# One far half turned by transfers, one weight split moved to VectorE, and a wait ahead of GpSimd's output-weight splits

## What was changed

Four edits. (1) In the last near chunk GpSimd waits for the sixth modulation sum (`late.summed`) before its first `out_w.split_lo`. (2) The hi part of the first near chunk's third weight block is made by VectorE; ScalarE makes that of later chunks at the end of the chunk before. (3) In far chunks the first half of the result is normalised for itself, turned in 32x32 blocks by VectorE, and its blocks are moved to their places by 16 transfers on SyncE's queue; the second half is turned by 4 TensorE transposes as before. (4) SyncE's order in a far chunk follows: these 16 transfers stand ahead of the fourth weight load, in the last chunk ahead of the loads of `w_out`.

```diff
     def first_hi_part(self, v, b):
-        v.wait_ge(self.w_loaded[b], CREDIT + 16)
-        self.nc.vector.tensor_copy(self.m.w_hi[:, b, :, :], self.m.w_raw[:, b, :, :]).then_inc(self.w_hi, 1)
+        v.wait_ge(self.w_loaded[b % 2], CREDIT + 16 * (b // 2 + 1))
+        if b >= 2:
+            v.wait_ge(self.proj, CREDIT + self.cum[b - 2])
+        self.nc.vector.tensor_copy(self.m.w_hi[:, b % 2, :, :], self.m.w_raw[:, b % 2, :, :]).then_inc(self.w_hi, 1)
...
     def act_part(self, act, c, gate_free, last, late):
-        self.split_hi_part(act, c, 2)
...
                 after.split_head(pool, 1)
+                pool.wait_ge(late.summed, CREDIT + (NCH - 1) * 2 * KT + 2 * (KT - 2))
                 for k in range(KT):
                     out_w.split_lo(pool, k)
...
                     take_low(COLS - 1)
+                    if not last:
+                        p.split_hi_part(act, c + 1, 2)
...
+                p.first_hi_part(v, 2)
...
+                def move_rows(sp, c):
+                    sp.wait_ge(y_normed, CREDIT + c * 3 + 2)
+                    blocks = sq[:, 0:512].rearrange("p (t r n) -> p r t n", r=QUADS, n=BLOCK)
+                    rows = m.y[:, 0:512].rearrange("p (t q n) -> p q t n", q=QUADS, n=BLOCK)
+                    for q in range(QUADS):
+                        for r in range(QUADS):
+                            sp.dma_start(rows[r * BLOCK:(r + 1) * BLOCK, q], blocks[q * BLOCK:(q + 1) * BLOCK, r])\
+                                .then_inc(rows_moved, 16)
+
                 def chunk(c, last):
                     p.move_v_blocks(sp, c)
                     if not last:
-                        p.load_next(sp, c)
+                        p.load_next(sp, c, (4, 5, 6))
+                    move_rows(sp, c)
+                    if not last:
+                        p.load_next(sp, c, (7,))
                     else:
                         for k in range(KT):
                             out_w.load(sp, p, k)
...
                         if t == 5:
                             square(0)
+                            root(0)
...
-                    act.wait_ge(summed, CREDIT + c * 4 + 3)
-                    nc.scalar.activation(roots, variances, ACT.Sqrt, scale=1.0 / P).then_inc(root_done, 1)
+                    root(1)
...
+                    def turn_row_blocks():
+                        v.wait_ge(y_normed, CREDIT + c * 3 + 1)
+                        nc.vector.transpose(sq[:, 0:512], y_sb[:, 0:512]).then_inc(y_normed, 1)
+
+                    def finish_moved():
+                        rows = m.y[:, 0:512]
+                        v.wait_ge(rows_moved, CREDIT + (c + 1) * 16 * QUADS * QUADS)
+                        nc.vector.scalar_tensor_tensor(rows, rows, m.sub_gain[:, :], m.gate[:, 0:512], ALU.mult, ALU.mult).then_inc(y_ready, 1)
...
                     for t in range(1, NQ):
                         if t + 1 < NQ:
                             row_max(0, t + 1)
+                        if t == NQ - 1:
+                            square_sums(0)
+                            variance(0)
                         combine(t)
                         if t + 1 < NQ:
                             row_max(1, t + 1)
-                    square_sums()
+                    normalise(0)
+                    turn_row_blocks()
+                    square_sums(1)
                     if not last:
                         p.split_lo_part(v, nc.vector, c, 5)
-                    root_mean_square()
-                    finish(0)
-                    finish(1)
+                    variance(1)
+                    normalise(1)
+                    finish_moved()
+                    finish_turned()
...
-                    for half in range(2):
-                        pe.wait_ge(y_normed, CREDIT + c * 2 + (half + 1))
-                        for t in range(4):
-                            mm = nc.tensor.transpose(m.psum[:, 6 + half, t * P:(t + 1) * P],
-                                                     y_sb[:, (4 * half + t) * P:(4 * half + t + 1) * P], m.ident[:, :])
-                        mm.then_inc(spread, 1)
+                    pe.wait_ge(y_normed, CREDIT + c * 3 + 3)
+                    for t in range(4):
+                        mm = nc.tensor.transpose(m.psum[:, 7, t * P:(t + 1) * P], y_sb[:, (4 + t) * P:(5 + t) * P], m.ident[:, :])
+                    mm.then_inc(spread, 1)
```

More of the change, by code:

```diff
@@ L1700, in differential @@
     turned, pt_ready, av_done = sem("turned"), sem("pt_ready"), sem("av_done")
-    y_raw, sq_done, summed = sem("y_raw"), sem("sq_done"), sem("summed")
+    y_taken, summed = sem("y_taken"), sem("summed")
+    rows_moved = sem("rows_moved")
     root_done, y_normed, spread = sem("root_done"), sem("y_normed"), sem("spread")
@@ L1715, in differential @@
     first_sums = m.stats[:, 32:32 + NQ]
-    COEFS = 2 * NQ + 1
+    COEFS = 2 * NQ + 2
     variances, roots, inv_rms = (m.stats[:, 40 + i * NQ:40 + (i + 1) * NQ] for i in range(3))
@@ L1824, in take_y, with root @@
                         act.wait_ge(av_done, CREDIT + c * NT + 4 * TPT * (half + 1))
-                        nc.scalar.activation(y_sb[:, cols], m.bank(7), ACT.Copy).then_inc(y_raw, 1)
+                        nc.scalar.activation(y_sb[:, cols], m.bank(7), ACT.Copy).then_inc(y_taken, 1)
                     def square(half):
                         cols = slice(half * 512, half * 512 + 512)
-                        act.wait_ge(y_raw, CREDIT + c * 2 + (half + 1))
-                        nc.scalar.activation(sq[:, cols], y_sb[:, cols], ACT.Square).then_inc(sq_done, 1)
+                        act.wait_ge(y_taken, CREDIT + c * 4 + 2 * half + 1)
+                        nc.scalar.activation(sq[:, cols], y_sb[:, cols], ACT.Square).then_inc(y_taken, 1)
+                    def root(half):
+                        cols = slice(4 * half, 4 * half + 4)
+                        act.wait_ge(summed, CREDIT + c * 6 + 3 * half + 2)
+                        nc.scalar.activation(roots[:, cols], variances[:, cols], ACT.Sqrt, scale=1.0 / P).then_inc(root_done, 1)
                     p.act_part(act, c, lambda e: e.wait_ge(y_ready, CREDIT + c * 2), lambda e: e.wait_ge(y_stored, CREDIT + c * 16),
@@ L1908, in combine @@
                         nc.vector.reciprocal(stat(t, 4), sum_of(1, t)).then_inc(coef, 1)
-                        v.wait_ge(coef, CREDIT + c * COEFS + (2 * t + 1))
+                        first = CREDIT + c * COEFS + 2 * t + (1 if t == NQ - 1 else 0)
+                        v.wait_ge(coef, first + 1)
                         nc.vector.tensor_scalar(stat(t, 5), sum_of(0, t), stat(t, 4), m.neg_lambda[:, :], ALU.mult, ALU.mult)\
                             .then_inc(coef, 1)
-                        v.wait_ge(coef, CREDIT + c * COEFS + (2 * t + 2))
+                        v.wait_ge(coef, first + 2)
                         e0, e1 = prob(0, t), prob(1, t)
@@ L1917, in by_query @@
                         return y_sb[:, half * 512:half * 512 + 512].rearrange("p (t n) -> p t n", n=P)
-                    def square_sums():
-                        nc.vector.scalar_tensor_tensor(first_sums, first_sums, EPS * P, first_sums, ALU.mult, ALU.mult).then_inc(coef, 1)
-                    def root_mean_square():
-                        for half in range(2):
[L1926 to L1946, removed]
+                    def variance(half):
+                        cols = slice(4 * half, 4 * half + 4)
+                        v.wait_ge(y_taken, CREDIT + c * 4 + 2 * half + 2)
+                        nc.vector.reduce_sum(variances[:, cols], sq[:, half * 512:half * 512 + 512].rearrange("p (t n) -> p t n", n=P), AX)\
+                            .then_inc(summed, 1)
+                        v.wait_ge(summed, CREDIT + c * 6 + 3 * half + 1)
+                        v.wait_ge(coef, CREDIT + c * COEFS + (2 * NQ - 1 if half == 0 else COEFS))
+                        nc.vector.tensor_tensor(variances[:, cols], variances[:, cols], first_sums[:, cols], ALU.add).then_inc(summed, 1)
@@ new lines, in square_sums, with normalise @@
+                    def square_sums(half):
+                        sums = first_sums[:, 4 * half:4 * half + 4]
+                        nc.vector.scalar_tensor_tensor(sums, sums, EPS * P, sums, ALU.mult, ALU.mult).then_inc(coef, 1)
+                    def normalise(half):
+                        cols = slice(4 * half, 4 * half + 4)
+                        v.wait_ge(root_done, CREDIT + c * 2 + half + 1)
+                        nc.vector.reciprocal(inv_rms[:, cols], roots[:, cols]).then_inc(summed, 1)
+                        v.wait_ge(summed, CREDIT + c * 6 + 3 * half + 3)
+                        inv = inv_rms[:, cols]
+                        nc.vector.tensor_tensor(by_query(half), by_query(half),
+                                                bass.AP(inv.tensor, inv.offset, [list(inv.ap[0]), [1, 4], [0, P]]), ALU.mult)\
+                            .then_inc(y_normed, 1)
@@ L1947, in finish, with finish_turned @@
```

(5 more changed lines are left out.)

## The program it belongs to

```python
def _diff_core(q, k, v, lam, scale):
    s = jnp.einsum('bhmqd,bhmkd->bhmqk', q, k).astype(jnp.float32) * scale
    p = jax.nn.softmax(s, axis=-1)
    a = (p[:, :, 0] - lam * p[:, :, 1]).astype(v.dtype)
    return jnp.einsum('bhqk,bhkv->bhqv', a, v)
...
def finish(t):                      # in the far mixer
    return _merge_heads(_rms_norm(t, subln_g) * (1.0 - lambda_init))
...
for l in range(DEPTH):
    sh, sc, g = _modulation(c, w_mod[l], b_mod[l])
    h = x * (1.0 + sc) + sh
    q, k, v, z = jnp.split(h @ w_in[l], 4, axis=-1)
    y = ...                         # near mixer (l = 0) or far mixer (l = 1)
    out = (y * jax.nn.silu(z)) @ w_out[l]
    x = _layer_norm(DEEPNORM_ALPHA * x + (1.0 + g) * out, ln_g[l], ln_b[l])
```

## Baseline

| what | value |
|---|---|
| time, median of 3 | 1762.17 us |
| the profiled execution's own time, its span | 1760.98 us, 1759.0 us |
| PE busy | 1724.1 us (98%) |
| DVE, ACT, POOL busy | 1287.8 (73%), 904.8 (51%), 372.3 (21%) us |
| mean granted TensorE clock | 0.995 |
| PE's longest wait inside the last near chunk (for `near_pt_lo`, DVE) | 5.9 us |
| PE's wait for the third block's `w_lo` in the first near chunk | 0.8 us |
| `w_out` block, issue to landing, median | 3.2 us |
| `far_v` block moves: count, size each | 128, 40.0 KB |

### Its profile

How to read it: one execution, slowest core, us unless ns; L and a number is a source line. 1 busy time by engine, 2 the same in 40 slices (tenths; PEclk the granted TensorE clock), 3 DMA queues, 4 the chain that set the end, 5 groups by cost and what they waited for, 6 DMA issues and landing times. The chain is left out here.

```text
span 1759.0 us, 30466 instructions
## 1 busy us (share of the span) xinstructions
PE 1724.1 (98%) x10125; PEld 1499.6 (85%) x10125; DVE 1287.8 (73%) x2253; ACT 904.8 (51%) x1578; POOL 372.3 (21%) x413
## 2 busy tenths in 40 slices
PE   7999999999999999799999999999999999999998
PEld 3898989898989898778878888898888888888886
DVE  6788787878787878839878484857758484848758
ACT  4665656565656565630247465554647374655500
POOL 2221212121212120449220010101010010103952
PEclk9999999999999999999999999999999999999999
DMA  9625252534343433526330110202020201102252
GB/s 359 154 56 140 52 135 55 130 60 125 65 122 69 118 74 98 117 81 218 120 99 13 34 42 12 63 12 63 0 63 12 51 24 30 44 12 72 93 172 109
DMA packets 173783, 148.14 MB, mean 84 GB/s; under 512 B 132610, under 2 KB 140962, under 8 KB 173604
## 3 DMA queue, kind: packets, MB, share of 16 engines
q1 hardware_dynamic: 154532, 117.51, 23.1%
q0 software_dynamic: 16464, 20.52, 5.8%
q10 hardware_dynamic: 2736, 9.44, 1.4%
HBM read 110.73 MB, written 17.79 MB: 73 GB/s over the span
## 5 line engine op out<-in xcount | busy, mean ns | idle before, releaser
L681 PE MATMUL acc<-h_hi,w_hi 128*128 128x512 f32 (+1 forms) x1408 | 523.0, 371 | 5.2 <-DVE h_lo L601 3.3
L681 PE MATMUL acc<-h_hi,w_lo 128*128 128x512 f32 (+1 forms) x1408 | 509.7, 362 | 0.0
L681 PE MATMUL acc<-h_lo,w_hi 128*128 128x512 f32 (+1 forms) x1408 | 509.0, 362 | 0.0
L681 PEld LDWEIGHTS acc<-h_hi,w_hi 128*128 128x128 f32 x1408 | 266.7, 189 | 44.0 <-DVE h_lo L601 4.1
L681 PEld LDWEIGHTS acc<-h_hi,w_lo 128*128 128x128 f32 x1408 | 266.0, 189 | 41.7
L681 PEld LDWEIGHTS acc<-h_lo,w_hi 128*128 128x128 f32 x1408 | 266.9, 190 | 34.8
L1903 DVE TENSOR_REDUCE stats<-acc 128x1 f32<-128x1280 f32 x128 | 189.7, 1487 | 42.1 <-PE acc L2014 40.6
L1812 ACT ACTIVATE far_prob<-acc,stats 128x1280 f32<-128x1280 f32 x128 | 170.2, 1330 | 22.6 <-DVE stats L1903 20.7
L1819 ACT ACTIVATE far_pt<-acc 128x512 f32<-128x512 f32 (+1 forms) x192 | 101.1, 526 | 154.5 <-PE acc L2023 151.3
L2014 PE MATMUL acc<-k_dup,q_stack 128*128 128x512 f32 (+1 forms) x768 | 176.6, 367 | 1.1 <-ACT far_prob L1812 0.5
L970 POOL TENSOR_TENSOR far_prob<-far_prob,far_rope 128x512 f32<-128x512 f32 x32 | 41.3, 1292 | 635.0 <-DVE far_prob L959 635.0
(11 more groups left out here) (230 smaller groups left out, 2897.4 us busy)
## 6 DMA issues: line engine op xcount, KB each, us to landing
w_raw<-in_w_in SPq DMA_DIRECT2D x64, 512.0 KB, 3.6
near_late_slots<-in_w_mod SPq DMA_DIRECT2D x64, 256.0 KB, 2.8
w_raw<-in_w_out SPq DMA_DIRECT2D x16, 512.0 KB, 3.2
w_raw<-y_t POOLq DMA_DIRECT2D x14, 448.0 KB, 5.4
near_values<-near_values POOLq DMA_DIRECT2D x16, 384.0 KB, 6.4
token_cols<-in_x_cols SPq DMA_DIRECT2D x8, 640.0 KB, 8.0
near_prob<-near_prob SPq DMA_DIRECT2D x128, 40.0 KB, 2.5
far_v<-far_v_blocks SPq DMA_DIRECT2D x128, 40.0 KB, 2.0
```

Source lines behind the costliest of these rows:

```text
L681: mm = nc.tensor.matmul(m.bank(self.bank_of(j, c), w), wt[:, b % 2, k, :], ht[:, k, t0:t0 + w], start=(k == 0 and i == 0), stop=(k == KT - ...
```

## Expected

PE, busy for 98% of the span, was taken to bound the kernel wherever the change acts. Sum: 1762.2 - 4 - 0.8 + 41 + 1.5 = 1800, plus 1 us for a slower start: 1801 us, range 1791 to 1811.

## Timing with the edit

The kernel now needs 2.4% more time.

The changed kernel takes 1804.25 us, the median of 6 runs (1803.16 to 1805.91); the kernel before takes 1762.05 us beside it. The ratio is 1.0242, with a 95% interval of 1.0231 to 1.0252: 42.2 us slower. The profiled execution's span grows from 1759.0 to 1802.4 us, by 43.4 us.

The account below looks back on a forecast made before the run.

Parts of the forecast that it names:

- the prediction's main term: Last far chunk: 16 row moves stand ahead of the eight w_out loads in SyncE's in-order queue; PE waits 41 us.
- a slower start of TensorE: After the long wait for w_out blocks in the last far chunk: 1 us added to the sum.
- the part over seven blocks of `w_out`: First piece of the output projection: PE ends it at about 1701 us, against about 1660 in the trace before.
- The moves were to begin: Last far chunk: ScalarE squares the first half at 1657.3 us; it is normalised and turned about 1662.5, some 5 us later.
- The 16 moves: Last far chunk, SyncE's queue: estimated 7 us to issue, as their blocks are smaller than far_v's, which took 11.74 us.
- GpSimd's share: After the first w_out block lands near 1673 us: seven blocks ready about 27.6 us later, near 1700.
- The transposes: End of each far chunk: 4 of 8 removed, half of 1.03 us, 0.5 us each; 8 chunks give back 4 us.
- The weight split moved to VectorE in the first near chunk: First near chunk: the split can give back at most its 0.8 us wait.
- GpSimd's wait for a modulation sum: Last near chunk: delaying the first lo split holds up ScalarE's w_out block, lengthening PE's stall by some 1.5 us.

## Looking back

### Why the prediction was right, and where its terms were off

The main cause of the measured 42.2 us: in the last far chunk the eight loads of `w_out` stand behind 16 row moves in SyncE's queue, and those wait for a result that is there only when TensorE already needs the first block. The first load is issued at 1669.86 us in place of 1600.39, and TensorE waits 38.0 us for the blocks. With the loads put ahead of the moves and nothing else changed, the kernel took 1759.51 us: 44.9 us are gone, as 42.2 us slower turn into 2.7 faster. In the kernel before, without any of the 16 moves, holding the loads back until ScalarE has squared the first half made it 28.2 us slower (1790.40 us).

That queue order was the prediction's main term, and it held: the moves stand at their semaphore, the loads behind them, and TensorE has nothing else to do. The Trainium skill ("DMA: Bandwidth & Descriptors", section "Anatomy of one DMA — SWDGE (gpsimd) path") states what lies behind it: DMA engines do not wait on semaphores, the issuing sequencer does so before it dispatches. SyncE's queue here agrees: nothing of the loads moves while SyncE stands at the moves' semaphore until 1659.58 us, though the first load could go some 60 us earlier (at 1598.46 us with the loads put ahead of the moves).

The size was closer than its terms deserve. The wait was forecast at 41 us, with 1 us for a slower start of TensorE behind it; taking it away gave back 44.9 us. TensorE was forecast to end the part over seven blocks of `w_out`, its first piece of the output projection, at about 1701 us and ended it at 1701.92 (1660.14 before). That this came out to 1 us is partly luck, as two differences cancel:

- The moves were to begin near 1662.5 us and began at 1659.58. From ScalarE's square of the first half to the first move it took 5.1 us, as forecast (5.2), but the square itself started 2.9 us early, at 1654.48 us in place of 1657.34. Some 1.3 us of these came from earlier chunks: VectorE's first combination of two softmax maps after 1620 us began at 1620.85 in place of 1622.10. The prediction took its times from the trace before the change and counted such savings apart, in its sum. The other 1.6 us it did not have: inside the chunk GpSimd stood idle for want of blocks, and all of VectorE's last seven combinations took 1.55 us, where beside GpSimd's splits they had taken 1.55 to 2.84. With only the loads held back in the kernel before, the chunk gained 1.6 us over the same stretch (1622.63 to 1656.26 us in place of 1622.10 to 1657.34).
- The 16 moves were estimated to take 7 us to issue, from 16 larger moves of `far_v` that took 11.74. They took 10.24. The size that was wrong is "these blocks are smaller": 16 KB each against 40 KB shortened an issue only from 0.73 to 0.64 us. These 3.2 us are the largest single difference from the forecast.

GpSimd's share held: from its first instruction on the first block to the end of the seventh lo part it took 27.0 us (1673.43 to 1700.42), where 27.6 were forecast.

The other terms:

- The transposes were to give back 4 us. From the start of a chunk's transposes to the next product, 8 took 0.79 us and 4 take 0.35, so 8 chunks give back 3.5 us. The prediction halved 1.03 us, the length of the row of 8 to its modelled end, which is more than the time by which the next instruction is held up.
- The weight split moved to VectorE in the first near chunk gave its gain: TensorE's 0.8 us wait for the third block's lo part is gone. With the loads ahead of the moves and GpSimd's wait taken out, what is left of the change takes 1757.28 us against 1762.21, 4.9 us faster, where these two gains make 4.3. Neither was run alone, so how the 4.9 us divide is read from the traces and not shown by a run.
- In the last near chunk, GpSimd's wait for a modulation sum ahead of its splits was to cost 1.5 us, through ScalarE's wait for a `w_out` block. The mechanism held; the size was 2.2 us by the medians of the kernel with the loads ahead of the moves, with this wait (1759.51) and without (1757.28).
- 1 us was set for a slower start of TensorE after its wait; it was 2.2 us behind the last wait, and some 0.8 us before that. It shows in the windows of the changed kernel (length, busy us of PE, PEld, DVE, ACT and POOL with instructions, granted clock, DMA share, GB/s):

```profile
1652.00:1678.00 26.00, 1.62 (x8) 1.23 (x8) 5.19 (x11) 3.91 (x6) 4.41 (x4) 0.56 0.20 53
1678.00:1702.00 24.00, 10.40 (x21) 5.39 (x20) 0.00 (x0) 0.00 (x0) 23.18 (x15) 0.50 0.39 129
1702.00:1706.00 4.00, 4.00 (x21) 4.00 (x20) 0.00 (x0) 0.60 (x1) 3.50 (x3) 0.50 0.41 115
1706.00:1712.00 6.00, 6.00 (x32) 5.24 (x32) 0.00 (x0) 0.99 (x2) 5.45 (x5) 0.95 0.27 76
1712.00:1718.00 6.00, 6.00 (x43) 5.46 (x42) 0.80 (x2) 2.22 (x4) 1.16 (x1) 1.00 0.00 0
```

After the wait of 24.38 us the granted clock is 0.50, the lower of TensorE's two levels (1.2 of 2.4 GHz), and it stays there through the short bursts and for the first 4 us of full work. The Trainium skill ("TensorE: Matmul & The Clock Gate", section "What's actually happening") says that the gate follows how busy the engine has lately been and that there are these two levels; the rows agree. While TensorE waits for blocks the slow clock costs nothing, since GpSimd sets the pace. It costs time from the last block on: that block's three products took 1.44 us (1700.48 to 1701.92), where three took 0.68 before (1659.46 to 1660.14). Then, from the end of the seven-block part to the next product of the output projection it is 5.48 us (1701.92 to 1707.40), where the kernel before needed 3.32 us (1660.14 to 1663.46) for the same instructions. That 2.2 us, less 0.4 for four transposes, is the 1.7 us by which the rest grew, up to the first product after the final transposes.

### What to carry to other kernels

Before a transfer that waits for a late result is put into a queue, look at what stands behind it in program order: its wait becomes the wait of all of them, and a loop's last round may have other work there than the rounds before it. When a busy engine is relieved by delaying another, follow what the delayed one releases; here, with GpSimd's splits held back, VectorE's sum became 4.2 us faster and the kernel 2.2 us slower, because the delayed split also frees the buffer of the next load. The gain of a part taken off the bounding engine is the time until its next instruction starts, not the length of a row.

### What the hardware showed that was not expected

- The issue of these two kinds of transfer on SyncE's queue hardly followed their size: 16 moves of 16 KB took 10.24 us, 16 of 40 KB took 11.74 us.
- Splits of GpSimd and VectorE's work slowed each other. In the last near chunk, with both running, VectorE's two sums took 5.61 us (1.40 alone) and GpSimd's two splits 5.31 us (4.64 alone). It was not always VectorE that lost most: with the loads ahead of the moves, in the last far chunk, a combination of VectorE's that began 0.61 us before a split took 1.88 us (1.55 with GpSimd idle) and the split 3.51 (2.34 with VectorE idle); one that began 0.90 us after a split took 2.83 us and the split 2.38. The Trainium skill ("GPSIMD Engine Reference", section "1. Specifications") says that the two share their SBUF interfaces and contend where a VectorE instruction has two SBUF inputs, as these sums and combinations have; the rows agree.
- TensorE's bursts of three products every 3.4 us did not lift the granted clock from 0.50; a product then followed the one before it after 0.43 us (1677.58 to 1678.01), against 0.23 us at full clock.
